# The even mixer's Fourier transform and short convolution inside its output projection, three-pass v steps, and two exponential banks in the scan

## What was changed

Three things are changed.

1. The DFT, the convolution and the split become the opening part (a "front") of the block of program of the output projection. Its first two weight blocks are split ahead of them. The small DFT tables come in the kernel's first block of program, the large ones with a load of their own at the new block's start. ScalarE and VectorE split the DFT's result straight from PSUM, and the projection takes the chunks of the convolution first. The modulation rows that the projection loads on the side use the space of values that are no longer needed.
2. A step of the v stage goes over all eight output banks three times: high times high, rest times high, high times rest, each with its own wait, in place of three matmuls in a row per bank after two waits.
3. In the scan the segment sums of even and odd chunks go to two PSUM banks. The exponential is written back to its bank, VectorE reads it there, and ScalarE's wait for VectorE ahead of it is replaced by a wait of TensorE for the product one chunk earlier.

```diff


@@ -334,6 +334,8 @@ (class NormFront)
             ACT_CASTS = (0, 1, 2, 4, 5, 6)
+            order = tuple(range(NCH))
+            side_in = None
...
@@ -550,9 +552,12 @@
...
@@ -580,6 +585,8 @@
                                          ada_rows[begin_row + 2 * p:begin_row + 2 * p + 2].rearrange("b p n -> p b n"))\
                               .then_inc(pair_in[p % PAIRS_IN], 16)
+                        if front is not None and front.side_in is not None:
+                            front.side_free(sp)
                         sp.dma_start(crow[:, :, :], cond_rows).then_inc(cond_in, 16)
...
@@ -653,14 +660,14 @@
                             for n in range(n_blocks):
                                 pe.wait_ge(pair_free, n + 1)
                                 pe.wait_ge(blocks_used, first + n + 1)
-                                for c in range(NCH):
+                                for k, c in enumerate(front.order):
                                     if n == 0:
                                         if front.by_token is not None:
                                             front.flip_chunk(pe, c)
-                                        front.chunk_split(pe, c)
+                                        front.chunk_split(pe, k)
                                     last = split_matmuls([b[:, 0:w] for b, w in zip(ps[n % 2], widths)],
                                                          wide[:, n % 2, 0, c * P:(c + 1) * P],
-                                                         wide[:, n % 2, 1, c * P:(c + 1) * P], moving, c, c == 0, c == NCH - 1)
+                                                         wide[:, n % 2, 1, c * P:(c + 1) * P], moving, c, k == 0, k == NCH - 1)
...
@@ -753,6 +760,9 @@
...
+        even_life = ExitStack()
+        dft_s = sb("dft_s", [P, 4 * P], into=even_life)
+        dft_loaded = sem("dft_loaded")
         with nc.Block() as block:
             @block.sync
             def _(sp):
@@ -762,108 +772,134 @@
                 sp.dma_start(xT[:, :, :], xin).then_inc(x_loaded, 16)
+                sp.dma_start(dft_s[:, :], dft_d[:, 2 * SAMPLE_TILES * SAMPLE:]).then_inc(dft_loaded, 16)
             @block.vector
             def _(dve):
                 nc.vector.memset(eps[:, :], EPS)
+        class DftFront:
+            order = (4, 5, 6, 7, 0, 1, 2, 3)
+            by_token = None
+            def __init__(self, pT, y2, into):
+                self.pT, self.y2 = pT, y2
+                dft = sb("dft", [P, 2, SAMPLE_TILES, SAMPLE], into=into)
+                self.dft, self.cos_t, self.sin_t = dft, dft[:, 0, :, :], dft[:, 1, :, :]
+                self.both_c, self.cos_p, self.sin_p = dft_s[:, 0:2 * P], dft_s[:, 2 * P:3 * P], dft_s[:, 3 * P:4 * P]
+                self.by_c = sb("by_c", [P, TILES, GROUPS, 2 * P], into=into)
+                PADDED = 8 * (GRID_W + 2) + PROMPT + 2
+                work = sb("conv_work", [P, 4, PADDED], into=into)
+                self.upad, self.conv = work[:, 0:2, :], work[:, 2:4, :]
+                flat = lambda ap, n: ap.rearrange("p a b -> p (a b)")[:, 0:n]
+                self.side_in = (flat(pT[:, 0:GROUPS, :], 2 * D_MODEL).rearrange("p (k n) -> p k n", k=2),
+                                flat(work[:, :, :], 2 * D_MODEL).rearrange("p (k n) -> p k n", k=2),
+                                flat(pT[:, 8:16, :], 2 * PAIRS_IN * D_MODEL).rearrange("p (a b n) -> p a b n", a=PAIRS_IN, b=2))
+                self.pf = [pb(f"pf{j}", into=into) for j in range(2)]
+                self.pfp = [pb(f"pfp{j}", into=into) for j in range(2)]
+                self.tables_in, self.chan_done, self.chan_used, self.pos_done, self.conved, self.his, self.split = (
+                    sem("dft_" + n) for n in ("tables_in", "chan_done", "chan_used", "pos_done", "conved", "his", "split"))
+                self.steps = TILES * GROUPS // 2
+            def on_banks(self, banks, flips):
+                self.pc = banks
+            def side_free(self, sp):
+                sp.dma_start(self.dft[:, :, :, :].rearrange("p k t u -> p (k t u)"),
+                             dft_d[:, 0:2 * SAMPLE_TILES * SAMPLE]).then_inc(self.tables_in, 16)
+                sp.wait_ge(self.chan_done, self.steps)
+                sp.wait_ge(self.conved, 2 * 4)
+            def sums(self, pe):
+                pe.wait_ge(dft_loaded, 16)
+                for n in range(self.steps):
+                    t, g = divmod(2 * n, GROUPS)
+                    if n >= 2:
+                        pe.wait_ge(self.chan_used, n - 1)
...
+                pe.wait_ge(self.chan_used, self.steps)
+                pe.wait_ge(self.tables_in, 16)
+                for g in range(GROUPS):
+                    if g >= 2:
+                        pe.wait_ge(self.split, 4 + g - 1)
...
+            def chunk_split(self, pe, k):
+                pe.wait_ge(self.split, k + 1)
+            def squares(self, act):
+                pass
+            def roots(self, act):
+                for n in range(self.steps):
+                    t, g = divmod(2 * n, GROUPS)
+                    act.wait_ge(self.chan_done, n + 1)
+                    nc.scalar.activation(self.by_c[:, t, g:g + 2, :].rearrange("p g c -> p (g c)"), self.pc[n % 2][:, :],
+                                         ACT.Copy).then_inc(self.chan_used, 1)
+            def modulate(self, act):
+                for j in range(4):
+                    act.wait_ge(self.conved, 2 * (j + 1))
+                    nc.scalar.activation(self.y2[:, 4 + j, 0, :], self.pT[:, 4 + j, :], ACT.Copy).then_inc(self.his, 1)
+                for g in range(GROUPS):
+                    act.wait_ge(self.pos_done, g + 1)
+                    nc.scalar.activation(self.y2[:, g, 0, 0:SAMPLE], self.pf[g % 2][:, :], ACT.Copy)
+                    nc.scalar.activation(self.y2[:, g, 0, SAMPLE:TOK], self.pfp[g % 2][:, 0:P], ACT.Copy).then_inc(self.his, 1)
+            def reciprocal(self, dve):
+                pT = self.pT
+                dve_steps.did(nc.vector.memset(self.upad[:, :, :], 0.0))
+                dve_steps.settle(dve)
...
+            def scale_and_split(self, dve, ahead):
+                y2 = self.y2
+                for j in range(4):
+                    dve.wait_ge(self.his, j + 1)
+                    nc.vector.tensor_tensor(y2[:, 4 + j, 1, :], self.pT[:, 4 + j, :], y2[:, 4 + j, 0, :].bitcast(F32),
+                                            ALU.subtract).then_inc(self.split, 1)
+                for g in range(GROUPS):
+                    dve.wait_ge(self.his, 4 + g + 1)
+                    nc.vector.tensor_tensor(y2[:, g, 1, 0:SAMPLE], self.pf[g % 2][:, :], y2[:, g, 0, 0:SAMPLE].bitcast(F32),
+                                            ALU.subtract)
+                    nc.vector.tensor_tensor(y2[:, g, 1, SAMPLE:TOK], self.pfp[g % 2][:, 0:P],
+                                            y2[:, g, 0, SAMPLE:TOK].bitcast(F32), ALU.subtract).then_inc(self.split, 1)
         def even_mixer():
-            with ExitStack() as ph:
+            with even_life, ExitStack() as ph:
                 pT = sb("pT", [P, N_EVEN_IN, TOK], into=ph)
                 with ExitStack() as h_life:
                     h2 = sb("h2_even", [P, NCH, 2, TOK], F32R, into=h_life)
                     front = NormFront(pT, [(h2, slice(0, TOK))], scale_of(scale_mix[0]), shift_of(SH1, 0))
                     project_split("even_in", N_EVEN_IN, [(h2, part) for part in HALVES], copy_halves(pT),
                                   side=(0, N_FIRST, N_ADALN), front=front, adaln=True)
-                between = ExitStack()
-                dft = sb("dft", [P, 2 * SAMPLE_TILES * SAMPLE + 4 * P], into=between)
...
-                        sp.dma_start(dft[:, :], dft_d).then_inc(dft_loaded, 16)
...
-                between.close()
                 y2 = sb("y2_even", [P, NCH, 2, TOK], F32R, into=ph)
-                split_into(y2, pT, NCH)
                 project_split("even_out", N_EVEN_OUT, [(y2, part) for part in HALVES], add_gated_halves(G1, 0),
-                              side=(1, 0, N_FIRST))
+                              side=(1, 0, N_FIRST), front=DftFront(pT, y2, ph))
         def grid(u):
@@ -1513,12 +1549,19 @@
                     def _(pe):
                         def step(b, s, start, stop):
+                            def products(w_part, a_part, begin, end):
+                                for d in range(NCH):
+                                    last = nc.tensor.matmul(outs[d][:, 0:DENSE], lhsT=wide[:, s, w_part, d * P:(d + 1) * P],
+                                                            rhs=acts[:, s, a_part, :], start=begin, stop=end)
+                                return last
+                            pe.wait_ge(whi_done, b + 1)
+                            pe.wait_ge(ahi_done, b + 1)
+                            products(0, 0, start, False)
                             pe.wait_ge(blocks_used, b + (first + 1))
+                            products(1, 0, False, False)
```

(73 more changed lines are left out.)

## The program it belongs to

```python
def even_mixer(h, w_in, conv_w, w_out, grid):
    p = h @ w_in
    a, bg, cg, v = jnp.split(p, [FNET_W, FNET_W + CONV_W, FNET_W + 2 * CONV_W], axis=-1)
    ya = fourier_mix(a)                       # real part of the 2-D DFT over (positions, 128 channels), 4 groups
    yb = bg * dwconv_centred(cg * v, conv_w, grid)
    return jnp.concatenate([ya, yb], axis=-1) @ w_out

def ssd_scan(x, dt, A, B, C, init):           # 5 chunks of 128 tokens, 8 groups of 4 heads
    ...
    cb = jnp.einsum("bclgn,bcsgn->bgcls", Cc, Bc)
    m = cb[:, :, None] * jnp.exp(segsum(dA))
    y_diag = jnp.einsum("bgrcls,bcsgrp->bclgrp", m, xdt)
    ...

def peer(h, w_q, sub_keys, u_tab, v_tab):     # act has 128 chosen experts per token out of 16,384
    ...
        act = jax.nn.gelu(jnp.einsum("tkd,td->tk", u, xt), approximate=False)
        return jnp.einsum("tk,tkd->td", gt * act, v)
```

## Baseline

| | |
|---|---|
| time, median of 3 (lowest to highest) | 4447.95 us (4441.27 to 4448.32) |
| profiled execution: its time, its span | 4462.7 us, 4461.1 us |
| granted TensorE clock, mean | 0.959 of full speed |
| busy: TensorE matmul, VectorE, GpSimd, ScalarE | 4136.2, 3273.2, 1914.2, 1622.0 us |
| v stages (two): 6144 matmuls of 448 columns | 1274.7 us busy |
| stretch 1300 to 1400 us (first v stage): TensorE, VectorE, DMA share | 97.14 us, 82.30 us, 1.00 |
| stretch 2280 to 2350 us (scan): TensorE, VectorE, DMA share | 63.12 us, 40.42 us, 0.08 |

### One profiled run, no edit

How to read it: one execution, slowest core, us unless ns; L and a number is a source line. 1 busy time by engine, 2 the same in 40 slices (tenths; PEclk the granted TensorE clock), 3 DMA queues, 4 the chain that set the end, 5 groups by cost and what they waited for, 6 DMA issues and landing times. The chain is left out here.

```text
span 4461.1 us, 60056 instructions
## 1 busy us (share of the span) xinstructions
PE 4136.2 (93%) x21972; PEld 3742.1 (84%) x21972; DVE 3273.2 (73%) x6123; ACT 1622.0 (36%) x2868; POOL 1914.2 (43%) x1108
## 2 busy tenths in 40 slices
PE   7879999999999999869899888899999999999997
PEld 7769899899888989847777668799998998889895
DVE  5867699789878878736656735417998997887886
ACT  3122333477633323232222222313335776323332
POOL 1123477655444545302121232235776554454552
PEclk9989999999999999979898899999999999999998
DMA  6443477899999999700101012225778999999994
GB/s 232 169 174 114 158 260 262 291 367 367 343 343 353 375 361 336 267 24 27 45 26 45 26 66 102 101 88 192 269 257 313 371 364 336 346 359 381 342 348 160
DMA packets 394752, 1043.97 MB, mean 234 GB/s; under 512 B 23520, under 2 KB 195808, under 8 KB 389728
## 3 DMA queue, kind: packets, MB, share of 16 engines
q1 hardware_dynamic: 282592, 635.28, 39.7%
q0 software_dynamic: 112000, 406.90, 24.9%
HBM read 918.22 MB, written 123.21 MB: 233 GB/s over the span
## 5 line engine op out<-in xcount | busy, mean ns | idle before, releaser
L523 PE MATMUL ov_p<-acts_p,wide_v_p 128*128 128x448 f32 x6144 | 1274.7, 370 | 48.8 <-DVE acts_p L1582 48.8
L523 PEld LDWEIGHTS ov_p<-acts_p,wide_v_p 128*128 128x128 f32 x6144 | 1166.5, 190 | 156.7 <-DVE acts_p L1582 41.7
L523 PE MATMUL he_p<-h_p,wide_early_p 128*128 128x448 f32 x3456 | 710.2, 366 | 2.7 <-POOL wide_early_p L1040 2.6
L523 PEld LDWEIGHTS he_p<-h_p,wide_early_p 128*128 128x128 f32 x3456 | 647.6, 188 | 59.7 <-issue 4.6
L523 PE MATMUL hl_p<-h_p,wide_late_p 128*128 128x448 f32 x2688 | 575.9, 370 | 15.4 <-DVE wide_late_p L1434 15.4
L523 PEld LDWEIGHTS hl_p<-h_p,wide_late_p 128*128 128x128 f32 x2688 | 499.5, 189 | 53.2 <-issue 15.9
L1040 POOL TENSOR_TENSOR wide_early_p<-ring,wide_early_p 128x1024 fp32r<-128x1024 f32 x144 | 362.0, 2515 | 254.2 <-ACT wide_early_p L1102 252.2
L1552 ACT ACTIVATE acts_p<-hidden_in_p 128x448 fp32r<-128x448 f32 x256 | 147.9, 578 | 715.4 <-DVE hidden_in_p L1578 715.0
L1291 DVE SCALAR_TENSOR_TENSOR acc_p<-rows_v_p,weight_p,acc_p 128x1024 f32<-128x1024 f32 x262 | 335.2, 1279 | 5.7
L1548 ACT ACTIVATE wide_v_p<-ring 128x1024 fp32r<-128x1024 f32 x256 | 269.0, 1051 | 167.8 <-PE ov_p L523 163.4
L1273 POOL DMA_INDIRECT rows_v_p<-in_v,ids_p x136 | 230.3, 1693 | 231.5 <-DVE acc_p L1291 186.2
(11 more groups left out here) (315 smaller groups left out, 6790.1 us busy)
## 6 DMA issues: line engine op xcount, KB each, us to landing
ring<-in_stream SPq DMA_DIRECT2D x162, 2048.0 KB, 11.0
hidden_in_p<-hidden SPq DMA_DIRECT2D x64, 896.0 KB, 16.4
gbuf_p<-gates SPq DMA_DIRECT2D x64, 832.0 KB, 12.7
hidden<-gelu_early_p SPq DMA_DIRECT2D x144, 224.0 KB, 2.9
gates<-staged_p SPq DMA_DIRECT2D x14, 2048.0 KB, 8.6
hidden<-gelu_late_p SPq DMA_DIRECT2D x112, 224.0 KB, 4.7
gates<-kept_p SPq DMA_DIRECT2D x12, 2048.0 KB, 8.0
ada_ineven_in<-in_ada_rows SPq DMA_DIRECT2D x16, 1024.0 KB, 4.9
```

The costliest lines, as they stand in the source:

```text
L523: last = nc.tensor.matmul(out, lhsT=w, rhs=rhs[:, c, part, cols_], start=start and n == 0, stop=stop and n == 2)
```

## Timing with the edit

The edit saved 0.73% of the run time.

| | before | after |
|---|---|---|
| time, median | 4448.14 us (4441.27 to 4449.76, 4 runs) | 4414.23 us (4414.06 to 4417.6, 4 runs) |
| ratio, 95% interval | | 0.9927 (0.9907 to 0.9947) |
| profiled execution, span | 4461.1 us | 4412.8 us |
| granted TensorE clock, mean | 0.959 | 0.965 |

The kernel became 33.9 us faster by the medians. The two profiled spans are 48.3 us apart: the profiled execution of before, with 4462.7 us, lies 14.8 us above the median of its own first three runs. So what a stage gains is not to be read from these two traces alone.

The account below looks back on a forecast made before the run. The prediction held that TensorE sets the pace where the change acts, so only its standing time can be won. It summed 19 + 17 + 8 = 44 us, from 4447.95 to 4404 us, range 4383 to 4432.

Parts of the forecast that it names:

- the even mixer: Between the even mixer's input and output projections: TensorE's standing time goes, the output projection begins near 231.5 instead of 250.44, about 19 us.
- the term of the v stages: V stages: two passes of 16 matmuls, 3.3 us of work, cover most of TensorE's 48.8 us of waits; counted 17 us.
- The loss that the prediction feared: V stages: 256 steps each pay 0.25 us for two added waits, 64 us, giving about 4468 us; slower had chance 0.05.
- The scan's term: Scan: a second bank removes a handoff between ScalarE and VectorE, targeting 17.3 us of waits before the output matmuls; counted 8 us.

## Review

### Why the prediction was right in sum, and wrong about the v steps and the scan's cause

The prediction said 4404 us (4383 to 4432), from 19 us in the even mixer, 17 us in the v stages and 8 us in the scan. The measured time is 4414.23 us, 33.9 us less than before, in the range and 10 us above the forecast. That it came so near is in part luck: some 13 us too many in the v stages stand against some 5 us too few in the other two.

**The main cause** is the even mixer: TensorE's standing time between the two projections is gone. With that change alone the kernel took 4427.83 us against 4452.88, a ratio of 0.9949 (0.9930 to 0.9968), or 22.7 us. The traces before and after split it up. From the input projection's last matmul to the output projection's first one it was 65.9 us (184.5 to 250.4) and is 46.0 us (183.7 to 229.7): 19.9 us, where the prediction had 19. The 12.50 us of waiting for tables and the 11.87 us of waiting for split weights have gone; 4.04 us of program border remain.

The other 2.4 us were not in the sum: the projection itself, as far as the next stage, is shorter (61.6 to 59.2 us). Before, it began after the pause of 11.87 us at a granted clock of 0.64; after, TensorE comes to it straight from the position products, at 1.00. Two stretches of before, then one of after (stretch, its length, busy time and count of PE, PEld, DVE, ACT, POOL, granted clock, DMA share, GB/s):

```profile
239.00:250.00 11.00, 0.00 (x0) 0.00 (x0) 5.97 (x8) 7.51 (x12) 2.05 (x1) 0.64 0.20 63
250.00:258.00 8.00, 7.56 (x35) 7.59 (x36) 3.70 (x7) 1.91 (x1) 2.63 (x2) 0.64 0.75 307
```

```profile
230.00:238.00 8.00, 8.00 (x57) 8.00 (x56) 6.34 (x13) 3.53 (x4) 0.00 (x0) 1.00 0.01 2
```

In the first 8 us of the projection 35 matmuls were recorded at a granted clock of 0.64, against 57 at 1.00 after. The longest matmul of this projection fell from 604 to 389 ns, with a median of 309 and 310: before, some of the first ones took twice as long, as at the lower level of the clock, 1.2 GHz in place of 2.4.

**The step that failed is the term of the v stages.** It held that the two passes which do not need the activations' rest, together 16 matmuls or 3.3 us of work, would cover TensorE's waits for it, 2.6 us in the mean, and counted 17 us. With the three passes alone the ratio was 0.9982 (0.9965 to 1.0), 8 us in place of 17, and between none and 16; the v stages' means over the runs with new and old steps are 4 us apart, inside their scatter. The prediction saw VectorE's 231.7 us of waiting for factors and took it for a discount; with the factors' loads thinned out it was found to set the pace (below). One wait of the kernel after, and two later ones (timelines of ScalarE, VectorE, SyncE and TensorE):

```profile
1270.50 0.58 ACT L1595 ACTIVATE acts_p<-hidden_in_p 128x448 fp32r<-128x448 f32 x1 [1.89 <-DVE hidden_in_p L1621]
...
1283.91 0.59 DVE L1620 TENSOR_TENSOR hidden_in_p<-hidden_in_p,gbuf_p 128x416 f32<-128x416 f32 x1 [9.43 <-DMA hidden_in_p<-hidden]
...
1284.53 0.62 DVE L1625 TENSOR_TENSOR acts_p<-hidden_in_p,acts_p 128x448 fp32r<-128x448 f32 x1
...
1285.17 0.37 SPq L1344 DMA_DIRECT2D gbuf_p<-gates  x1
1285.20 3.22 PE L1554 MATMUL ov_p<-acts_p,wide_v_p 128*128 128x448 f32 x8 [2.21 <-DVE acts_p L1625]
```

```profile
1366.94 40.74 PE L1554 MATMUL ov_p<-acts_p,wide_v_p 128*128 128x448 f32 x192 [2.09 <-DVE acts_p L1625]
1409.69 10.60 PE L1554 MATMUL ov_p<-acts_p,wide_v_p 128*128 128x448 f32 x51 [2.01 <-DVE acts_p L1625]
```

VectorE gets a group's factors at 1283.91, and TensorE goes on 1.29 us later, with the third pass. The load of the group after that one is issued at 1285.17, as VectorE ends its subtraction (L1625). This is a circle of transfer, VectorE and issue in which no step waits for a matmul. The subtraction itself belongs to the block before: its inputs were there when ScalarE's cast ended, at 1271.08, but the program places it behind the wait for the next group's factors, and TensorE and the next load both wait for it. What the other order of these two would be worth was not measured. From 1366.94 to 1409.69 it takes 42.75 us for 192 matmuls of 40.74 us: with two of the three passes done, TensorE begins each wait later, but the wait ends when the circle says so. So, as far as these rows show, the advance counts once, not at each wait.

The test is to take load off the transfers: with the gates loaded only for the first two groups of each stage and used again for the later ones, whose own gates are left out, the old steps took 4406.51 us, ratio 0.9892 (0.9869 to 0.9914), and TensorE waited 12.9 us, at the two starts only; the three passes took 4399.76 us, ratio 0.9871 (0.9848 to 0.9894). ScalarE, before its casts of the weights, waited for TensorE 838.6 us with the old steps and without these loads, against 163.4 us in the kernel before and 30.1 with all three changes: only without these loads does TensorE set the pace throughout. So it is the transfers that cost some 48 us here (the old steps' ratio): in the traces 36 us of TensorE's waits (48.8 to 12.9) and 12 us of the matmuls' own time (1274.7 to 1262.8). The order of the passes is worth some 4 us in the stages with or without them, which with all loads does not stand out from the scatter. What exactly the passes are worth with all loads stays open: between none and 16 us, and the waits of two traces with three passes, 28.5 and 43.1 us, differ widely.

The loss that the prediction feared, 0.25 us at each of 256 steps for two added waits, or 64 us, did not come: the v stages were no longer with the three passes (1309.7 us in the mean) than without (1313.8). No run shows an added wait at that price.

**The scan's term had about the right size and the wrong cause.** The prediction put 8 us on a shorter handoff between ScalarE and VectorE through the second bank, and aimed at the 17.3 us that TensorE waits before the output matmuls. Those waits are 17.2 us after, so that the size came near is luck. The scan's change alone gave a ratio of 0.9972 (0.9952 to 0.9991), and the scan's stretch a mean of 604.0 us in place of 614.1, about 10 us. With the two banks and their waits kept, but the exponential written to SBUF and read there, the stretch was 615.4 us, in one run: no gain. What helped is where VectorE reads, which the prediction did not name. With both operands in SBUF, a pair of its products took 2.54 us beside GpSimd's multiplication of the spans and 1.29 us away from it; with the exponential in PSUM it took 1.29 us beside the same work. Over 80 products that is 72.9 us before, 72.8 with the two banks and SBUF, and 51.5 after; TensorE's waits before the products with the carried states are 9.0, 9.0 and 0.9 us. In "SBUF — State Buffer", section "Who interferes with whom", the Trainium skill says that a VectorE instruction with two SBUF inputs contends with a GpSimd instruction that reads SBUF, and one with at most one SBUF input outside certain modes does not; the trace agrees, with these 2.54 and 1.29 us.

The sums close: by the stretches 22.4 us for the even mixer, about 10 for the scan and about 4 for the v stages make 36 us, against 33.9 measured (24 to 41 by the interval). The last two are means over few traces.

### What to carry to other kernels

Standing time that the busiest engine shows between two blocks of program was the safest gain to forecast here (19 us foretold, 22.4 found), and the matmuls behind the pause had a price too, as they started at a granted clock of 0.64. Waits of an engine that end each time with the same transfer are not removed by giving that engine other work first; follow the chain that issues the next transfer, see whether the engine is on it, and look for work that the program holds behind the wait though its inputs are there. When VectorE and GpSimd work at the same time, compare the mean of a group with its median (here 951 and 693 ns): reading one operand from PSUM brought the mean down to 686.

### What the runs showed of the hardware

- VectorE was also held up where the change put GpSimd's split of the first two weight blocks beside the convolution, whose products read both operands from SBUF: after, the first product of the convolution took 2.56 us and its short second part 2.44 us, where the next ones took 0.69 and 0.28.

```profile
189.30 5.12 POOL L649 TENSOR_TENSOR wideeven_out<-ring,wideeven_out 128x1024 fp32r<-128x1024 f32 x2 [16.83 <-ACT wideeven_out L616]
189.65 2.56 DVE L868 TENSOR_TENSOR conv_work<-pT 128x512 f32<-128x512 f32 x1
...
192.13 2.44 DVE L871 TENSOR_TENSOR conv_work<-pT 128x128 f32<-128x128 f32 x1
...
197.89 0.69 DVE L868 TENSOR_TENSOR conv_work<-pT 128x512 f32<-128x512 f32 x1
198.49 0.28 DVE L871 TENSOR_TENSOR conv_work<-pT 128x128 f32<-128x128 f32 x1
```

It cost nothing here, as the position products ran until 229.66 and the rest (the low part) of the convolution's chunks was ready at 213.5.

- ScalarE's exponential of 128x512, read from PSUM, took 582 ns written to PSUM (after) and 597 ns written to SBUF (before).
